# A hybrid decoder layer on eight cores: orders of the front redone, and both gates of a chunk on four quarters of TensorE's array

**Profiler page.** How to read it: one execution, slowest core, us unless ns; L and a number is a source line. 1 busy time by engine, 2 the same in 40 slices (tenths; PEclk the granted TensorE clock), 3 DMA queues, 4 the chain that set the end, 5 groups by cost and what they waited for, 6 DMA issues and landing times.

```text
span 178.8 us, 1919 instructions; the slowest of 8 cores (174.9 to 178.8 us)
## 1 busy us (share of the span) xinstructions
PE 160.8 (90%) x728; PEld 89.6 (50%) x728; DVE 72.2 (40%) x131; ACT 64.8 (36%) x104; POOL 26.2 (15%) x44
## 2 busy tenths in 40 slices
PE   7299999769999979999995999799999999999960
PEld 7178888445488412877884363233333333323310
DVE  0089999789338995747880021300000000000030
ACT  0588925511797399704835020101200110111011
POOL 2026750200100079700000011010000000000001
PEclk9858999999999999999997599999999999999995
DMA  4899999999989699990899999999999999999702
GB/s 73 138 344 287 368 291 349 335 341 346 323 244 348 172 341 295 317 400 15 257 286 302 281 335 304 335 350 350 350 341 346 365 339 337 335 352 372 293 0 59
DMA packets 9976, 51.93 MB, mean 290 GB/s; under 512 B 1264, under 2 KB 1648, under 8 KB 4464
## 3 DMA queue, kind: packets, MB, share of 16 engines
q1 hardware_dynamic: 9888, 51.68, 88.8%
q10 hardware_dynamic: 80, 0.13, 0.2%
HBM read 51.54 MB, written 0.26 MB: 290 GB/s over the span
## 4 chain that ended last, share of the span: by engine, by line
PE 36%; issue 34%; DMA 8%; SPq 7%; DVE 7%; ACT 6%; POOL 1%; POOLq 0%; DVEq 0%; ACTq 0%
PE ps L365 9%; DMA raw<-w_stream_dram 8%; PE ps L377 5%; PE ps L380 4%; PE ps L481 4%; PE ps L383 4%; SPq L222 3%; SPq L218 2%; PE ps L524 2%; ACT split L673 2%; PE ps L532 2%; PE ps L506 1%; DVE hidden L949 1%; DVE hidden L926 1%; DVE split L847 1%
## 5 line engine op out<-in xcount | busy, mean ns | idle before, releaser
L365 PE MATMUL ps<-raw,u 128*64 128x512 f32 x64 | 28.9, 596 | 0.5 <-DVE u L1063 0.5
L366 PE MATMUL ps<-raw,u 128*64 128x512 f32 x64 | 28.9, 596 | 0.0
L365 PE MATMUL ps<-raw,f 128*64 128x512 f32 x64 | 28.2, 593 | 0.0
L366 PE MATMUL ps<-raw,f 128*64 128x512 f32 x64 | 28.2, 593 | 0.0
L1070 DVE TENSOR_TENSOR y<-ps,h 128x512 f32<-128x512 f32 x1 | 0.7, 692 | 54.5 <-PE ps L366 54.5
L365 PEld LDWEIGHTS ps<-raw,f 128*64 128x64 f32 x64 | 8.7, 137 | 17.9 <-issue 17.9
L365 PEld LDWEIGHTS ps<-raw,u 128*64 128x64 f32 x64 | 8.4, 137 | 16.7 <-issue 15.9
L377 PE MATMUL ps<-split,u_hi 128*128 128x512 f32 x48 | 14.9, 419 | 1.8 <-issue 1.8
L303 POOL TENSOR_TENSOR rstd<-mean_sq,minus_half 128x1 f32<-128x1 f32 x4 | 2.2, 550 | 97.3 <-DVE mean_sq L983 97.3
L380 PE MATMUL ps<-split,u_hi 128*128 128x512 f32 x48 | 13.6, 391 | 0.0
L383 PE MATMUL ps<-split,u_lo 128*128 128x512 f32 x48 | 13.5, 390 | 0.0
(11 more groups left out here) (137 smaller groups left out, 258.5 us busy)
## 6 DMA issues: line engine op xcount, KB each, us to landing
raw<-w_stream_dram SPq DMA_DIRECT2D x43, 1024.0 KB, 18.0
xt<-x_cols_dram SPq DMA_DIRECT2D x8, 256.0 KB, 8.5
raw<-w_stream_dram SPq DMA_DIRECT2D x8, 256.0 KB, 8.9
raw<-w_stream_dram SPq DMA_DIRECT2D x2, 512.0 KB, 28.8
gate_w<-gate_w_dram SPq DMA_DIRECT2D x1, 256.0 KB, 16.4
xo<-x_own_dram SPq DMA_DIRECT2D x1, 256.0 KB, 11.2
final_gain<-final_g_dram SPq DMA_DIRECT2D x2, 128.0 KB, 10.4
bias<-bias_table_dram SPq DMA_DIRECT2D x1, 196.0 KB, 17.6
```

The lines of the kernel that those rows point to most:

```text
L365: pe.matmul(dst[0:OWN, :], act, weights[:, first_col:first_col + COLS], start=first, stop=last)
L366: return pe.matmul(dst[OWN:P, :], act, weights[:, first_col + COLS:first_col + 2 * COLS], start=first, stop=last)
```

**Timings so far.**

| what | value |
|---|---|
| median of 3 timed runs | 181.93 us (181.45 to 199.45) |
| the profiled execution: its own time, its span | 181.07 us, 178.8 us |
| spans of the eight cores | 174.9 to 178.8 us |
| mean granted TensorE clock, die 0 and die 1 | 0.951 and 0.966 |
| busy: PE, DVE, ACT, POOL | 160.8, 72.2, 64.8, 26.2 us |
| DMA | 51.93 MB, mean 290 GB/s over the span |

**Task.**

```python
u = rms_norm(x, norm1_g)
q, k, v, xl, gl = split(u @ w_in)                 # 1024 -> 5 x 512
q, k = partial_rope(q), partial_rope(k)           # 8 heads of 64, first 16 dims rotated
attn = dilated_attention(q, k, v)                 # softmax over keys t - j*d, three patterns (w, d)
# rg_lru_branch(xl, gl):
xc = conv_b + sum(xp[:, j:j + S] * conv_w[j] for j in range(4))
r = sigmoid(blockdiag(xc, w_r) + b_r)             # 8 blocks of 64 x 64
i = sigmoid(blockdiag(xc, w_i) + b_i)
log_a = -8 * r * softplus(-lam)
h_t = exp(log_a) * h_{t-1} + sqrt(1 - exp(2 * log_a)) * (i * xc)
lru = gelu(gl) * h
mixed = concat(rms_norm(attn, attn_out_g), rms_norm(lru, lru_out_g))
h = x + mixed @ w_out
h = h + square(relu(rms_norm(h, norm2_g) @ w_mlp_up)) @ w_mlp_down   # 1024 -> 4096 -> 1024
return rms_norm(h, final_g)
```

**Modification.**

- TensorE: 25 warm-up matmuls instead of 12. The four matmuls of a chunk's gates are put so that the input gate's halves come out crossed: block e of the recurrence gate on columns e, block e of the input gate on columns 1 - e, so the four use four different quarters of the array. The own projection is no longer interrupted by the gates of chunks 2 and 3; these come after the first two turned key tiles and after the first block of the values.
- ScalarE: the input gate is evicted in two activations of 64 partitions, each to the other half of the partitions (the host swaps the halves of its bias). The exponential for the softplus comes first of all; the roots of chunks 2 and 3 come ahead of the exponentials of attention; the splits of V and the own rows change places in the order.
- VectorE: the softplus series comes first of all; it adds up the squares of x, which GpSimd did before; K's second split, V's splits and the recurrences of chunks 2 and 3 change places.
- GpSimd: makes the own columns of u, which VectorE did before; the restart of chunk 2 comes after the rotation of the own rows.

```diff
--- before.py
+++ after.py
@@ -144,6 +144,9 @@
         raw += tenants
 
         banks = [ctx.enter_context(nc.psum_tensor(f"ps{n}", [P, 2 * COLS], f32)) for n in range(4)]
+
+        def half_of(e):
+            return slice(e * HEAD_DIM, (e + 1) * HEAD_DIM)
 
         def bank(b, cols=COLS):
             return banks[b // 2][:, (b % 2) * COLS:(b % 2) * COLS + cols]
@@ -304,11 +307,11 @@
 
             pool.memset(q_bd[:, :, :], 0.0).then_inc(q_zeroed, 1)
 
-            for kb in range(1, KB):
-                pool.wait_ge(x_squared, kb + 1)
-                if kb > 1:
-                    pool.wait_ge(x_sq_added, kb - 1)
-                pool.tensor_tensor(x_sq_sum[:, :], x_sq_sum[:, :], x_sq[:, kb % 2, :], ALU.add).then_inc(x_sq_added, 1)
+            pool.wait_ge(params_sem, 16)
+            for kb in range(KB):
+                pool.wait_ge(x_in[kb], 16)
+                pool.tensor_scalar(u_own[:, kb, :], xt[:, kb, SEQ - OWN:SEQ], params[:, PAR_N1_G + kb:PAR_N1_G + kb + 1], None, ALU.mult)\
+                    .then_inc(own_ready, 1)
 
             pool.wait_ge(row_mean, 1)
             pool.tensor_tensor(rstd[:, 0:TILES], mean_sq[:, 0:TILES], minus_half[:, :], ALU.pow).then_inc(rstd_ready, 1)
@@ -342,9 +345,9 @@
             for kt in range(KEY_TILES):
                 pool.wait_ge(k_rows_ready, kt + 1)
                 rope_tile(k_rows[:, kt, :], kt)
-            restart(2)
             pool.wait_ge(qg_ready, 1)
             rope_tile(qg_rows[0:OWN, :], KEY_TILES, OWN)
+            restart(2)
             restart(3)
 
             pool.wait_ge(lru_mean, 1)
@@ -474,11 +477,11 @@
                     pe.wait_ge(gate_w_sem, 16)
                     pe.wait_ge(xl_evac, 2)
                 else:
-                    pe.wait_ge(gate_evac, 2 * c)
-                for g in range(2):
-                    for e in range(2):
-                        part = slice(e * HEAD_DIM, (e + 1) * HEAD_DIM)
-                        last = pe.matmul(bank(GATE_BANKS[g])[part, :], gate_w[part, g, c, :], hidden[part, c % 2, :], start=True, stop=True)
+                    pe.wait_ge(gate_evac, 3 * c)
+                for e in range(2):
+                    for g in range(2):
+                        last = pe.matmul(bank(GATE_BANKS[g])[half_of(e ^ g), :], gate_w[half_of(e), g, c, :], hidden[half_of(e), c % 2, :],
+                                         start=True, stop=True)
                 last.then_inc(gates_done, 1)
 
             def turn_keys(kt):
@@ -601,7 +604,7 @@
                     pe.matmul(bank(b, P), ones[:, :], ones[:, :], start=True, stop=True)
 
             pe.wait_ge(consts_ready, 1)
-            keep_warm(2, 12)
+            keep_warm(2, 25)
             lru_input(range(6))
             row_sums()
             lru_input(range(6, 7))
@@ -612,13 +615,12 @@
             keys(range(2, 3))
             gates(1)
             keys(range(3, KB))
-            own_input(range(4))
-            gates(2)
-            own_input(range(4, KB))
-            gates(3)
+            own_input(range(KB))
             turn_keys(0)
             turn_keys(1)
+            gates(2)
             values_of(range(1))
+            gates(3)
             turn_keys(2)
             values_of(range(1, 2))
             turn_own()
@@ -719,11 +721,13 @@
                 if c == 0:
                     act.wait_ge(decay_ready, 1)
                 act.activation(gate_r[:, c % 2, :], bank(GATE_BANKS[0]), ACT.Tanh, bias=half_bias[:, c:c + 1], scale=0.5).then_inc(gate_evac, 1)
-                act.activation(gate_i[:, c % 2, :], bank(GATE_BANKS[1]), ACT.Tanh, bias=half_bias[:, CB + c:CB + c + 1], scale=0.5).then_inc(gate_evac, 1)
+                for e in range(2):
+                    act.activation(gate_i[half_of(e), c % 2, :], bank(GATE_BANKS[1])[half_of(1 - e), :], ACT.Tanh,
+                                   bias=half_bias[half_of(1 - e), CB + c:CB + c + 1], scale=0.5).then_inc(gate_evac, 1)
 
             def decays(c):
 
-                act.wait_ge(gate_evac, 2 * c + 1)
+                act.wait_ge(gate_evac, 3 * c + 1)
                 act.activation(decay_a[:, c % 2, :], gate_r[:, c % 2, :], ACT.Exp, bias=decay[:, 0, c:c + 1], scale=decay[:, 0, c:c + 1]).then_inc(a_done, 1)
                 act.wait_ge(a_done, c + 1)
                 act.activation(gate_r[:, c % 2, :], gate_r[:, c % 2, :], ACT.Tanh, bias=decay[:, 1, c:c + 1], scale=decay[:, 1, c:c + 1]).then_inc(tanh_done, 1)
@@ -743,15 +747,15 @@
                 act.activation(prob_t[:, p, :, :], bank(SCORE_BANKS[p % 2], KEYS).rearrange("p (t s) -> p t s", s=P), ACT.Copy).then_inc(prob_t_ready, 1)
 
             act.wait_ge(params_sem, 16)
+            act.activation(small[:, 0, :], params[:, PAR_LAM:PAR_LAM + CB], ACT.Abs).then_inc(exp_lam, 1)
+            act.wait_ge(exp_lam, 1)
+            act.activation(small[:, 1, :], small[:, 0, :], ACT.Exp, scale=-1.0).then_inc(exp_lam, 1)
             for kb in range(KB):
                 column_hi(kb)
                 lru_hi(kb)
                 column_square(kb)
             split_hi(UNIT_K)
             split_hi(UNIT_K + 1)
-            act.activation(small[:, 0, :], params[:, PAR_LAM:PAR_LAM + CB], ACT.Abs).then_inc(exp_lam, 1)
-            act.wait_ge(exp_lam, 1)
-            act.activation(small[:, 1, :], small[:, 0, :], ACT.Exp, scale=-1.0).then_inc(exp_lam, 1)
             act.wait_ge(scale_spread, 1)
             act.activation(row_scale[:, :], bank(SCALE_SPREAD), ACT.Copy).then_inc(scale_ready, 1)
             last_tap(0)
@@ -760,27 +764,27 @@
             decays(0)
             gate_tanh(1)
             decays(1)
-            split_hi(UNIT_V)
             root(0)
             root(1)
             last_tap(2)
+            split_hi(UNIT_V)
             last_tap(3)
             for kt in range(KEY_TILES):
                 evacuate_rows(kt)
             split_hi(UNIT_V + 1)
+            evacuate_own_rows()
             gate_tanh(2)
             decays(2)
-            evacuate_own_rows()
             gate_tanh(3)
             decays(3)
             act.wait_ge(own_evac, 3)
             act.activation(gl_sq[:, :], gl_t[:, :], ACT.Square).then_inc(gl_squared, 1)
             act.wait_ge(gl_arg_ready, 1)
             act.activation(gl_sq[:, :], gl_arg[:, :], ACT.Tanh, scale=(2.0 / np.pi) ** 0.5).then_inc(gl_tanh, 1)
+            root(2)
+            root(3)
             for p in range(PAIRS):
                 exponentials(p)
-            root(2)
-            root(3)
             for p in range(PAIRS):
                 evacuate_probs(p)
             for kt in range(KEY_TILES):
@@ -852,14 +856,16 @@
                 dve.wait_ge(hi_done, kb + 1)
                 dve.tensor_tensor(lo[:, cols], raw[raw_slot(n)][:, cols], hi[:, cols].bitcast(f32), ALU.subtract).then_inc(lo_done, 1)
 
-            def own_columns(kb):
-                dve.wait_ge(u_hi_done, kb + 1)
-                dve.tensor_scalar(u_own[:, kb, :], xt[:, kb, SEQ - OWN:SEQ], params[:, PAR_N1_G + kb:PAR_N1_G + kb + 1], None, ALU.mult)\
-                   .then_inc(own_ready, 1)
+            def add_square(kb):
+
+                if kb > 1:
+                    dve.wait_ge(x_sq_added, kb - 1)
+                dve.tensor_tensor(x_sq_sum[:, :], x_sq_sum[:, :], x_sq[:, kb % 2, :], ALU.add).then_inc(x_sq_added, 1)
 
             def column_lo(kb):
                 gain = params[:, PAR_N1_G + kb:PAR_N1_G + kb + 1]
                 dve.wait_ge(own_ready, kb + 1)
+                dve.wait_ge(u_hi_done, kb + 1)
                 dve.wait_ge(x_squared, kb + 1)
                 dve.scalar_tensor_tensor(u_lo[:, kb, :], xt[:, kb, :], gain, u_hi[:, kb, :].bitcast(f32), ALU.mult, ALU.subtract).then_inc(u_ready, 1)
 
@@ -931,7 +937,7 @@
 
             def gated_input(c):
 
-                dve.wait_ge(gate_evac, 2 * c + 2)
+                dve.wait_ge(gate_evac, 3 * c + 3)
                 dve.scalar_tensor_tensor(gate_i[:, c % 2, :], gate_i[:, c % 2, :], 1.0, hidden[:, c % 2, :], ALU.add, ALU.mult).then_inc(gated, 1)
 
             def root_argument(c):
@@ -982,27 +988,26 @@
                 dve.wait_ge(ready, 1)
                 dve.tensor_scalar(mean_sq[:, stat:stat + 1], bank(b, 1), 1.0 / count, EPS, ALU.mult, ALU.add).then_inc(done, 1)
 
-            dve.wait_ge(params_sem, 16)
+            softplus_series()
+            softplus()
             for kb in range(KB):
-                own_columns(kb)
                 lru_lo(kb)
                 column_lo(kb)
+                if kb > 0:
+                    add_square(kb)
+            row_scales()
             split_lo(UNIT_K)
-            row_scales()
-            split_lo(UNIT_K + 1)
-            softplus_series()
-            softplus()
             dve.wait_ge(own_spread, 1)
             dve.tensor_copy(rstd[:, OWN_SCALE:OWN_SCALE + 1], bank(OWN_SPREAD)[:, TILES:TILES + 1]).then_inc(own_scale, 1)
             evacuate_lru(0)
             evacuate_lru(1)
             conv(0)
             conv(1)
+            split_lo(UNIT_K + 1)
             gated_input(0)
```

(20 more changed lines are left out.)

**Forecast.** TensorE and what feeds it were taken to bound the kernel in turn; about 10 us won by the own projection's end, mostly lost again, left 4.4 us: 181.9 - 4.4 = 177.5 us, predicted as 177.6 us, range 174.8 to 180.8.

**Outcome.** New time over old: 1.0647, so slower.

| | before | changed |
|---|---|---|
| median of four runs beside each other | 182.16 us | 193.71 us |
| all runs | 181.45, 181.93, 182.39, 199.45 | 192.68, 193.58, 193.83, 194.40 |
| ratio | | 1.0647, 95% interval 1.058 to 1.0715 |

The changed kernel was slower by 6.5%, and the forecast was 177.6 us. The ratio leaves out the one slow execution of before, 199.45 us, though all four executions of the changed kernel were of that kind, with TensorE's granted clock at 0.81 on two to six of the cores.

A forecast was written before the change was run, and what follows sets the result against it.

The forecast's parts named there:

- the last one of the sum: End of the kernel: the last value matmul's 4.4 us carried over in full, 181.9 - 4.4 = 177.5 us.
- The LRU input started at full clock: Start of the LRU input: its first four matmuls, 2.04 us at half clock, against 1.15 us later.
- The keys started: Start of the keys on TensorE: about 5 us earlier, after the warm-up, softplus and u_lo savings.
- The own projection ended: End of the own projection on TensorE: about 10 us earlier, from all front savings together.
- Gates on four quarters: Chunk gates: about 1.0 us instead of 1.93 us, four times, 3.7 us, against 0.6 us more per ScalarE eviction.
- The wait of 2.0 us for the square of the branch: TensorE's wait of 2.00 us behind the last value matmul: claimed to stay.
- A second step: End of attention's values: the last value matmul was expected 4.4 us earlier.
- the 6 of the forecast's own working: After the own projection: rotations, gate evictions, own-row evacuation and table loads leave waits of some 6 us.
- The half-clock risk: Turned keys or probabilities: new waits of 2 to 3 us drop the granted clock; gain shrinks to nothing, 182 us.
- The warm-up: Ahead of the LRU input: thirteen more warm-up matmuls fit the gap and save about 2.8 us over the block.
- the row sums: LRU input: waiting for the row sums gives back about 1 us of the warm-up's saving.

**Why the prediction was wrong.**

It forecast 177.6 us (174.8 to 180.8), faster; 193.7 us was measured.

**The main cause: the granted clock of TensorE on some cores.** In the profiled execution of the changed kernel cores 2 to 5 ended at 172.9 to 175.5 us with a mean clock of 0.95 to 0.98, and cores 0, 1, 6 and 7 at 188.4 to 191.5 us with 0.83 to 0.86. The windows of core 7 show the fall, and the way back near the end (length, busy PE, PEld, DVE, ACT, POOL, granted clock, DMA share, GB/s):

```profile
16.00:18.00 2.00, 2.00 (x10) 1.64 (x10) 2.00 (x4) 2.00 (x5) 1.56 (x2) 0.98 0.94 200
18.00:20.00 2.00, 2.00 (x10) 1.65 (x9) 2.00 (x4) 0.81 (x2) 0.59 (x1) 0.81 0.95 278
...
178.00:180.00 2.00, 2.00 (x12) 0.72 (x10) 0.00 (x0) 0.00 (x0) 0.00 (x0) 1.00 0.00 0
```

TensorE had been at full clock from about 4 us, in the warm-up matmuls, to nearly 18 us, with one gap of 0.9 us. It then kept 0.81 to about 178 us, but for one short half-clock stretch, and had 1.00 again for the last 7 us of the MLP; core 6 did the same. Cores 0 and 1 fell at about 60 us, behind the own projection, and stayed low to the end of the MLP. The MLP (the up and down projections behind the output projection) alone then took 71.4 us (core 1) where it took 58.6 us on core 3 and in the kernel before. The Trainium skill (TensorE: Matmul & The Clock Gate, "Seeing it yourself") tells of a peak-current limiter that takes a die to 13/16 of the clock, 1.95 GHz, once a third core of it runs dense matmuls. The trace agrees with that in the level, 0.81, and nearly in the price: 58.6 us would be 72.1 us at 13/16 (an estimate from that page's figure), and 71.4 us was measured. It does not agree in the reach: here cores 0 and 1 fell and cores 2 and 3 of the same die never did, so in these runs it goes by pairs.

**What of it is the change's, and what the chip's.** Call an execution low when at least two cores have a mean clock under 0.9. On two chips, where no core stayed low in the changed kernel, it took 178.08 and 178.7 us, both times 0.9856 of the kernel before. On a third the changed kernel was low in six of six executions (194.6 us) and the kernel before in seven of eleven (199.4 us), always with two cores only. With a warm-up of 12 matmuls in the changed kernel all eight executions there were low, and with the gates of before all six. So neither the longer warm-up nor the gates on four quarters are needed for it; what is left are the orders of the engines' work. They keep TensorE going with fewer gaps (the waits of 1.78 us ahead of the keys and 1.28 us in the own projection are gone), but that this is the reason is not shown: cores 6 and 7 had fallen by 18 us, ahead of both places.

That the change makes the fall likelier rests on counts: on the third chip 20 of 20 executions with the new orders were low, 7 of 11 without. If all had the same chance, the four without a low core would all fall to the kernel before about once in 95 times. The six of the changed kernel alone wouldn't show it (about once in seven), nor would the measured result alone, four of four against one of four by their times (about once in fourteen); on the first chip the changed kernel and its parts had none in 24 and the kernel before one in 15. Which of the orders does it is open: they weren't undone one by one on the third chip, nor was the long warm-up tried in the kernel before there. Each chip was met in one job, so the chip and the hour aren't told apart either.

**The comparison.** The 1.0647 sets executions of the changed kernel that all had cores at 0.81 against three of before that had none. Like with like the change gains both times: 0.9856 with no low core, and 194.60 / 199.40 = 0.976 with them. What it lost in the result is the chance of an execution without them.

**The step that failed** is the last one of the sum. The prediction had the last value matmul, and with it the end, come 4.4 us earlier, and wrote "181.9 - 4.4 = 177.5 us": it carried the MLP's 58.6 us over at the clock of the traced execution of before. On core 1 the MLP took 71.4 us, and that core came to it at 113.55 us and not at 107.71 us as core 3 did: 12.8 us in the MLP and 5.8 us ahead of it. Among the times before 199.45 us stood beside 181.45 us, where low executions of that kernel were later found on other chips (198.6 to 201.0 us): the sign that another level was 18 us away; the prediction named only the half clock behind a wait as its risk and put it at 182 us.

**The steps that held**, on the four cores that stayed clear of 0.81, by the middle of the cores. The LRU input started at full clock. The keys started at 33.4 us and not 38.2 us (5 us earlier forecast). The own projection ended at 59.5 us and not 69.3 us (10 forecast). Gates on four quarters took 1.09 us against 1.93 us (1.0 forecast). The wait of 2.0 us for the square of the branch stayed.

**A second step, too large in size.** The last value matmul, forecast 4.4 us earlier, came at 90.9 us and not 93.5 us: 2.6 us. Core 3 alone shows 4.3 us (89.9 against 94.2 us), but it is one of the latest cores of before and the earliest of the changed kernel. Of the nearly 10 us won by the end of the own projection some 7 were given back, and not the 6 of the forecast's own working.

**The half-clock risk, and the size of the gain without a low core.** Without a low core the kernel gained 2.6 to 2.7 us (180.65 to 178.08, 181.38 to 178.7) and not 4.4, about what the last value matmul shows. The risk that the prediction named, that new waits drop the granted clock and eat up the gain, did come, in small: TensorE waits 1.2 and 1.9 us for GpSimd's rotations at the turned keys, and its granted clock then falls to 0.50 for about 3 us on seven of eight cores, so the first gates behind it take 1.99 us and not 1.09. With the gates of before in the changed kernel, TensorE is 1.5 us later there, waits 1.4 us, keeps its clock, and the kernel took 176.57 us, 0.9784 of before (0.9756 to 0.9813), against 0.9856 (0.9799 to 0.9913). So in that one job without low cores the four-quarter gates look like a step back of 1.5 us in these orders, although each is 0.84 us shorter. That the half-clock stretch is the reason is not shown: the one traced execution with these gates had the stretch and took 176.41 us all the same. On the chip where cores were at 0.81, the four-quarter gates are 3.3 us better (194.6 against 197.9 us), as the cores that fall early come late to the turned keys and don't wait there.

**The warm-up.** It was forecast at 2.8 us less 1 us for the row sums; measured 1.2 us in the changed kernel (179.28 us with 12 matmuls, 178.08 us with 25; on the second chip 179.78 and 178.7 us) and nothing in the kernel before (180.84 against 180.65 us). There VectorE's order holds the keys back to 38.1 us on core 3 anyway, and four other cores fall to half clock later in the LRU input instead.

**What to carry to other kernels.**

When the times before hold an outlier of 10%, price it as a level of its own, for the change may move its chance: look at span and clock of every core before you write a line of the sum, and compare executions of the same clock only. Compare all cores, too, and not one with its namesake: core 3 gave 4.3 us where the cores together gave 2.6. A busy TensorE at 0.81 looks like a busy TensorE at 1.00; read the granted clock, or count matmuls in equal long windows (96 against 80 in 20 us). An engine made faster ahead of a wait that another engine ends only lengthens the wait, and the wait can cost clock too, as behind the 1.94 us at the turned keys. Taking the time out of the later engine first (here GpSimd's rotations) is the next thing to try; no run here did.

**What the runs showed of the hardware.**

- There is a level of the granted clock of 0.81, entered by pairs of neighbouring cores: in the low executions cores 0 and 1, 2 and 3, 4 and 5 or 6 and 7 are low together, one to four pairs at once.
- The three jobs, each on a chip of its own, differ. In the first no execution of the changed kernel or of a part of it had low cores (0 of 24), and one of fifteen of the kernel before. In the second, cores 6 and 7 of the changed kernel were at 0.81 from about 14 to 30 us, then back at 1.00 with TensorE still busy, and at 0.81 again from 48 to 67 us. In the third they stayed at 0.81 from about 15 us to the last 8 us of the MLP, much as in the measured result.
- The price of a low pair: in the kernel before, on the third chip, mean core span 196.5 us against 176.9 us of the other cores in the same executions.
- The four matmuls of a chunk's gates, on four quarters of the array, take 1.09 us at a granted clock of 1.00 and 1.29 us at 0.81; two quarters at a time they take 1.93 and 2.33 us.
- VectorE's u_lo instruction took 1.77 us beside GpSimd's additions and 0.74 us without them, in the kernel before; with the additions moved to VectorE (0.68 us each) it took 0.74 to 0.80 us.
